# Squares of a norm summed on VectorE before the product with ones, and one key projection placed earlier

## The chip, the cores and the metric

The kernel runs on one core of a Trainium2 chip. The metric is the device time of one execution in microseconds (us), as the median of several runs. The engines have short names in the rows: PE is TensorE, PEld its weight loads, DVE is VectorE, ACT is ScalarE, POOL is GpSimd, SP is SyncE, which issues most DMAs.

## The reference

The whole program is one step of a hybrid decoder layer on 1024 prompt tokens and 64 sample tokens: RWKV-7 heads and attention heads side by side, a hierarchical mixture of experts, a gate and a last norm. The change touches only its first stage: the norm of the input and the first columns of the input projection.

```python
def _rmsnorm(x, g):
    xf = x.astype(jnp.float32)
    y = xf * lax.rsqrt(jnp.mean(xf * xf, axis=-1, keepdims=True) + RMS_EPS)
    return (y * g.astype(jnp.float32)).astype(x.dtype)
...
    u = _rmsnorm(h, norm_mix)
    proj = u @ w_in
    P = proj[..., :RWKV_PROJ]
...
    k = Pm[..., C:2 * C]
...
    xw = Pm[..., o:o + DECAY_LORA]
...
    w = -jax.nn.softplus(-(w0 + jnp.tanh(xw) @ w2)) - 0.5
```

## The kernel before

The program is a row of blocks, one for each stage, and every engine goes through a barrier between two blocks. The first block is `inputs`, the second `rwkv`. The order on each engine is written out by hand: an engine takes its instructions in program order, and `wait_ge` on a semaphore holds it and all that stands behind.

`inputs` works on the transposed input `g.uT`, 128 partitions by 8 slices `k` of 1024 features by 1088 tokens, in three chunks of tokens (`CHUNKS`: 352, 352 and 384 columns). In the profile this tile has the name `h`, since it lies in the memory of `g.h`, and all PSUM banks are `banks`. Each chunk goes through these steps:

- SP loads the chunk in two halves of four slices each (L107), with `wl`, the low-rank columns of the projection (L110), between the second and the third chunk, and then the weights of the key projection first of three (L117) and the constants (L119).
- ACT squares each slice (`squares`, L139) into `sq`, a ring of four buffers. A square from the fifth on waits until the matmul four before it has read its buffer (L138).
- PE multiplies each square by a matrix of ones and adds the eight slices up in bank `n` (`sums`, L179): 8 matmuls for a chunk, 24 in all. The result has the sum in every partition. Each of these f32 matmuls, and each of the others of this stage, is two MATMUL records and two LDWEIGHTS records in the trace.
- DVE takes the mean (L218), ACT the square root (`root`, L144), DVE the reciprocal (L220) and eight products in place, one for each slice (L224), each of which raises `normed`.
- PE makes the low-rank product (`lora`, L185, bank 3 + `n`), slice by slice as `normed` allows. ACT copies it out (`out`, L74), and DVE mixes neighbouring tokens (`shift`, L228 and L230).

PE's order before is `sums(0)`, `sums(1)`, `lora(0)`, `sums(2)`, `lora(1)`, `lora(2)`, then the last 32 low-rank columns of all chunks (the tail, L198, bank 6), then the key projection of the three chunks (L206, banks 0 to 2, which `sums` used before). Behind it stands the block's end and the next block's first matmul (L514). DVE's order is `norm(0)`, `norm(1)`, `norm(2)`, each with its mean, reciprocal and eight products in a row, and then the shifts.

## Time and profile before

| | us |
|---|---|
| median of 3 runs | 1588.3 |
| lowest and highest run | 1587.68, 1589.41 |
| profiled execution, its time | 1594.11 |
| profiled execution, its span | 1592.0 |
| stage `inputs`, first record of PE to end of its last | 8.22 to 60.34 |

The mean granted clock of TensorE in the profiled execution was 0.979 of full speed. A row of a timeline has the start in us, the length in us, the engine, line and operation, the tiles and the number of instructions merged in it. In brackets stands the idle time ahead of it and what ended it.

### The profile page before, as it was taken

The numbers are of one execution on the slowest core, as the hardware profiler recorded it, in microseconds if no ns is written. First come the engines' busy times: TensorE is split into PE (matmuls) and PEld (weight loads), VectorE is DVE, ScalarE is ACT, GpSimd is POOL, SyncE is SP. The second block draws the span as 40 slices with busy tenths as digits, with TensorE's granted clock in tenths as the row PEclk, the third lists the DMA queues.
The fourth block names the chain that finished last, engine by engine and source line by source line (L and its number), as shares of the span: only waits on it lengthen the run. The fifth ranks groups of instructions, "written<-read, shape, count | busy, mean of one in ns | idle before, by whom it ended". The sixth has DMA issues, their size and how long they took to land. (4 is left out here: it accounts for less than half of the span.)

```text
span 1592.0 us, 31627 instructions
## 1 busy us (share of the span) xinstructions
PE 1490.5 (94%) x13470; PEld 1005.8 (63%) x13470; DVE 639.8 (40%) x1476; ACT 465.4 (29%) x974; POOL 53.8 (3%) x57
## 2 busy tenths in 40 slices
PE   7898999999999988999999999999999999995996
PEld 4566676676676565777676755556868777662442
DVE  5445455544553245244343533237341111103654
ACT  4513435435432335223140411122111111111444
POOL 0000000000000000000000000000100101002100
PEclk9999999999999999999999999999999999996999
DMA  5100100200110128345342583024989999994221
GB/s 204 30 28 2 42 17 16 71 17 20 41 45 9 44 81 308 148 161 187 115 179 110 189 321 127 27 83 171 390 338 374 381 372 377 377 360 158 95 80 46
DMA packets 57560, 244.42 MB, mean 154 GB/s; under 512 B 8173, under 2 KB 18631, under 8 KB 47687
## 3 DMA queue, kind: packets, MB, share of 16 engines
q1 hardware_dynamic: 46871, 205.96, 34.7%
q0 software_dynamic: 6176, 22.02, 4.4%
q10 hardware_dynamic: 4368, 14.36, 2.3%
q8 instruction: 109, 1.79, 0.5%
q14 instruction: 36, 0.29, 0.1%
HBM read 209.25 MB, written 29.73 MB: 150 GB/s over the span
## 5 line engine op out<-in xcount | busy, mean ns | idle before, releaser
L494 PE MATMUL banks<-h,w 128*128 128x352 f32 (+1 forms) x528 | 179.0, 485 | 0.0
L494 PEld LDWEIGHTS banks<-h,w 128*128 128x128 f32 x528 | 97.7, 194 | 54.4 <-issue 4.6
L2094 PEld LDWEIGHTS banks<-cache,we 128*128 128x128 f32 x1088 | 123.4, 192 | 11.8 <-issue 7.2
L2094 PE MATMUL banks<-cache,we 128*128 128x96 f32 (+1 forms) x1088 | 124.7, 275 | 3.4 <-DVE cache L2432 3.4
L2432 DVE COPY cache<-banks 128x512 f32<-128x512 f32 (+1 forms) x54 | 31.6, 627 | 220.1 <-PE banks L2073 219.9
L2710 PE MATMUL banks<-we,unT 128*128 128x512 f32 x256 | 114.0, 603 | 1.4 <-DVE unT L2661 1.4
L2016 PE MATMUL banks<-cache,mixed 128*128 128x512 f32 x256 | 111.5, 593 | 1.0 <-PEq L1386 1.0
L1445 PE MATMUL banks<-h,w 128*128 128x352 f32 (+1 forms) x288 | 88.4, 469 | 0.0
L2710 PEld LDWEIGHTS banks<-we,unT 128*128 128x128 f32 x256 | 48.9, 194 | 60.3 <-issue 58.6
L2016 PEld LDWEIGHTS banks<-cache,mixed 128*128 128x128 f32 x256 | 48.0, 190 | 58.5 <-issue 58.5
L2116 PE MATMUL banks<-we,gated 128*96 128x512 f32 (+2 forms) x192 | 79.5, 595 | 0.0
L1445 PEld LDWEIGHTS banks<-h,w 128*128 128x128 f32 x288 | 54.5, 190 | 32.2
L1458 PEld LDWEIGHTS banks<-w,h 128*128 128x128 f32 (+1 forms) x576 | 65.6, 186 | 10.9 <-issue 8.9
L1458 PE MATMUL banks<-w,h 128*128 128x128 f32 (+1 forms) x576 | 69.2, 277 | 2.8 <-PEq L384 2.4
L1754 DVE CUSTOM_DVE_ANT_0 score<-banks,count 128x512 f32<-128x512 f32 (+3 forms) x96 | 50.9, 555 | 28.8 <-PE banks L1487 28.4
L2186 ACT ACTIVATE cache<-banks 128x512 f32<-128x512 f32 (+1 forms) x54 | 29.2, 592 | 106.9 <-PE banks L2116 106.9
L1498 PE MATMUL banks<-ident,score 128*128 128x128 f32 x288 | 41.2, 279 | 11.0 <-ACT pT L1610 5.8
L1649 ACT ACTIVATE score<-score,ntop 128x128 f32<-128x128 f32 (+7 forms) x64 | 48.9, 767 | 2.1 <-DVE ntop L1761 1.5
L2223 ACT ACTIVATE gated<-banks 128x192 f32<-128x192 f32 (+1 forms) x22 | 7.8, 354 | 140.7 <-PE banks L2094 140.7
L2116 PEld LDWEIGHTS banks<-we,gated 128*96 128x96 f32 (+2 forms) x192 | 28.0, 165 | 29.9 <-issue 29.7
L1635 ACT ACTIVATE vt<-banks 128x512 f32<-128x512 f32 (+3 forms) x16 | 6.5, 408 | 136.2 <-PE banks L1458 136.2
L541 PE MATMUL banks<-h,w 128*128 128x352 f32 (+1 forms) x96 | 42.4, 527 | 2.8 <-DVE xb L1187 2.2
(434 smaller groups left out, 2478.2 us busy)
## 6 DMA issues: line engine op xcount, KB each, us to landing
we<-in_weg SPq DMA_DIRECT2D x24, 1024.0 KB
we<-in_weu SPq DMA_DIRECT2D x24, 1024.0 KB
we<-in_wed SPq DMA_DIRECT2D x24, 1024.0 KB
cache<-in_kcj SPq DMA_DIRECT2D x4, 5120.0 KB, 15.9
cache<-in_vcj SPq DMA_DIRECT2D x4, 5120.0 KB, 15.6
cache<-in_weg SPq DMA_DIRECT2D x8, 1024.0 KB
cache<-in_weu SPq DMA_DIRECT2D x8, 1024.0 KB
cache<-in_wed SPq DMA_DIRECT2D x8, 1024.0 KB
```

Of the source, the lines that this page charges most:

```text
L494: mm = pe.matmul(out[:, 0:w], w3[:, KIND[q], kd, :], g.uT[:, kd, a:a + w], start=(kd == 0), stop=(kd == KD - 1))
L541: mm = pe.matmul(bank[4 + at_ % 3][:, 0:w], wqkv[:, kd, i, :], g.uT[:, kd, a:a + w], start=(kd == 0), stop=(kd == KD - 1))
L1445: mm = pe.matmul(bank[QK[i][n]][:, 0:w], w3[:, k, i, :], g.uT[:, k, a:a + w], start=(k == 0), stop=(k == KD - 1))
L1458: mm = pe.matmul(bank[b][0:rows, 128 * (t - t0):128 * (t - t0) + 128], g.uT[:, k, 128 * t:128 * t + rows], w3[:, k, 2, :], start=(k == 0), ...
L1498: mm = pe.transpose(bank[x % 2][:, 128 * (b - b0):128 * (b - b0) + 128], score[:, i % 2, hh, 128 * b:128 * b + 128], g.ident[:, :])
L1649: act.activation(score[:, i % 2, hh, 0:n], score[:, i % 2, hh, 0:n], ACT.Exp, bias=ntop[:, u % 4:u % 4 + 1], accum_out=total[:, u:u + 1]). ...
L1754: dve.tensor_tensor_reduce(out=score[:, i % 2, hh, 512 * b:512 * b + w], in0=bank[4 + 2 * hh + (b if i >= 4 else i % 2)][:, 0:w], in1=coun ...
L2016: mm = pe.matmul(bank[2 * part + i][:, :], rows[:, k, 128 * t:128 * t + 128], wo[:, J * part + k, 512 * i:512 * i + 512], start=(k == 0), ...
L2094: mm = pe.matmul(bank[6 + u % 2][:, 128 * (2 * a + f):128 * (2 * a + f) + CAPS[e]], weights[load_of[e] % NW][a][:, k, 128 * f:128 * f + 12 ...
L2116: mm = pe.matmul(bank[2 * (u % 2) + c][64 * i:64 * i + CAPS[e], :], hT[u % 2][:, f, 64 * i:64 * i + CAPS[e]], weights[load_of[e] % NW][2][ ...
L2432: last = dve.tensor_copy(xT[u % 2][:, 4 * c:4 * c + 4, 0:n], bank[4 + c][:, :].rearrange("p (k q) -> p k q", k=4)[:, :, 0:n])
L2710: mm = pe.matmul(bank[4 + 2 * (t % 2) + i][:, :], uT[:, t % 2, k, :], wp[:, k, 512 * i:512 * i + 512], start=(k == 0), stop=(k == KD - 1))
```

## The change

Three things are changed, all of them in `inputs`. `sq` has eight buffers in place of four, one for each slice of a chunk. On DVE a new step `add(n, half)` adds the squares of four slices to one: two additions (L220 of the new kernel), a drain, and a third (L222), which raises the new semaphore `added`. PE's `sums` then has two matmuls for a chunk in place of eight, 6 in all, each of which waits for `added`. ACT squares in groups of four, and waits for the chunk before to be summed half by half. On DVE the mean is taken out of `norm`, and means and additions are placed between the norms. On PE the key projection is a function `keys(n)`: `keys(0)` stands behind `sums(2)` and in front of `lora(1)`, `keys(1)` and `keys(2)` stand where all three stood. The wait for `meaned` ahead of the key projection is gone.

```diff
@@ -133,10 +133,9 @@
                     for k in ks:
                         if k % 4 == 0:
                             act.wait_ge(x_in[2 * n + k // 4], 16)
-                        m = KD * n + k
-                        if m >= 4:
-                            act.wait_ge(summed, m - 3)
-                        act.activation(sq[:, m % 4, 0:w], g.uT[:, k, a:a + w], ACT.Square).then_inc(squared, 1)
+                        if n and k % 4 == 0:
+                            act.wait_ge(summed, 2 * (n - 1) + k // 4 + 1)
+                        act.activation(sq[:, k, 0:w], g.uT[:, k, a:a + w], ACT.Square).then_inc(squared, 1)
 
                 def root(n):
                     a, w = CHUNKS[n]
@@ -148,12 +147,12 @@
                     raw_out(act, bank[3 + n], n, raw[0]).then_inc(evac, 1)
 
                 squares(0, range(KD))
-                squares(1, range(3))
+                squares(1, range(4))
                 root(0)
-                squares(1, range(3, KD))
-                squares(2, range(3))
+                squares(1, range(4, KD))
+                squares(2, range(4))
                 root(1)
-                squares(2, range(3, KD))
+                squares(2, range(4, KD))
                 out(0)
                 root(2)
                 out(1)
@@ -173,10 +172,9 @@
             def _(pe):
                 def sums(n):
                     a, w = CHUNKS[n]
-                    for k in range(KD):
-                        m = KD * n + k
-                        pe.wait_ge(squared, m + 1)
-                        pe.matmul(bank[n][:, 0:w], g.ones[:, :], sq[:, m % 4, 0:w], start=(k == 0), stop=(k == KD - 1)).then_inc(summed, 1)
+                    for half in range(2):
+                        pe.wait_ge(added, 2 * n + half + 1)
+                        pe.matmul(bank[n][:, 0:w], g.ones[:, :], sq[:, 4 * half, 0:w], start=(half == 0), stop=(half == 1)).then_inc(summed, 1)
 
                 def lora(n):
                     a, w = CHUNKS[n]
@@ -185,12 +183,20 @@
                         mm = pe.matmul(bank[3 + n][:, 0:w], wl[:, k, 0:128], g.uT[:, k, a:a + w], start=(k == 0), stop=(k == KD - 1))
                     mm.then_inc(done, 1)
 
+                def keys(n):
+                    a, w = CHUNKS[n]
+                    for k in range(KD):
+                        mm = pe.matmul(bank[n][:, 0:w], g.w3[:, 128 * (KD + k):128 * (KD + k) + 128], g.uT[:, k, a:a + w], start=(k == 0), stop=(k == KD - 1))
+                    mm.then_inc(g.sems["early"]["k_mm"], 1)
+
                 pe.wait_ge(params, 32)
                 sums(0)
                 sums(1)
                 pe.wait_ge(w_in, 16)
                 lora(0)
                 sums(2)
+                pe.wait_ge(g.sems["early"]["w3_k"], 16)
+                keys(0)
                 lora(1)
                 lora(2)
                 for k in range(KD):
@@ -198,13 +204,8 @@
                         mm = pe.matmul(bank[6][32 * n:32 * n + 32, 0:w], wl[:, k, 128:160], g.uT[:, k, a:a + w], start=(k == 0), stop=(k == KD - 1))
                         if k == KD - 1:
                             mm.then_inc(tail, 1)
-
-                pe.wait_ge(g.sems["early"]["w3_k"], 16)
-                pe.wait_ge(meaned, 3)
-                for n, (a, w) in enumerate(CHUNKS):
-                    for k in range(KD):
-                        mm = pe.matmul(bank[n][:, 0:w], g.w3[:, 128 * (KD + k):128 * (KD + k) + 128], g.uT[:, k, a:a + w], start=(k == 0), stop=(k == KD - 1))
-                    mm.then_inc(g.sems["early"]["k_mm"], 1)
+                keys(1)
+                keys(2)
 
             @block.vector
             def _(dve):
@@ -212,10 +213,21 @@
                 mu = (g.prm[:, c:c + 1], g.prm[0:32, c + 1:c + 2])
                 blocks = lambda x: x.rearrange("p (b t) -> p b t", b=NB)
 
+                def add(n, half):
+                    w, k = CHUNKS[n][1], 4 * half
+                    for i in (0, 2):
+                        dve.wait_ge(squared, KD * n + k + i + 2)
+                        dve.tensor_tensor(sq[:, k + i, 0:w], sq[:, k + i, 0:w], sq[:, k + i + 1, 0:w], ALU.add)
+                    dve.drain()
+                    dve.tensor_tensor(sq[:, k, 0:w], sq[:, k, 0:w], sq[:, k + 2, 0:w], ALU.add).then_inc(added, 1)
+
+                def mean(n):
+                    a, w = CHUNKS[n]
+                    dve.wait_ge(summed, 2 * (n + 1))
+                    dve.tensor_scalar(rstd[:, a:a + w], bank[n][:, 0:w], 1.0 / D, RMS_EPS, ALU.mult, ALU.add).then_inc(meaned, 1)
+
                 def norm(n):
                     a, w = CHUNKS[n]
-                    dve.wait_ge(summed, KD * (n + 1))
-                    dve.tensor_scalar(rstd[:, a:a + w], bank[n][:, 0:w], 1.0 / D, RMS_EPS, ALU.mult, ALU.add).then_inc(meaned, 1)
                     dve.wait_ge(rooted, n + 1)
                     dve.reciprocal(rstd[:, a:a + w], rstd[:, a:a + w])
                     dve.drain()
@@ -244,8 +256,18 @@
                     dve.memset(raw[i][:, 0:1], 0.0)
                 dve.memset(ends[:, 1, :], 0.0)
                 dve.wait_ge(params, 32)
-                for n in range(3):
-                    norm(n)
+                add(0, 0)
+                add(0, 1)
+                mean(0)
+                add(1, 0)
+                norm(0)
+                add(1, 1)
+                mean(1)
+                add(2, 0)
+                norm(1)
+                add(2, 1)
+                mean(2)
+                norm(2)
                 dve.wait_ge(evac, 2)
                 shift(0, 0, 704).then_inc(first, 1)
                 dve.wait_ge(evac, 3)
@@ -2831,7 +2853,7 @@
 
 NAMES = dict(
     early="s_const k_mm w3_r w3_k w3_v wwa_in0 edges",
-    inputs="x0 x1 x2 x3 x4 x5 squared summed meaned rooted normed w_in done evac tail tail_evac first mixed mixed_b params",
+    inputs="x0 x1 x2 x3 x4 x5 squared added summed meaned rooted normed w_in done evac tail tail_evac first mixed mixed_b params",
     rwkv="wwa_in1 wg_in0 wg_in1 s0_in0 s0_in1 v_mm r_mm w_mm a_mm g_mm k_ev v_ev r_ev w_ev a_ev g_ev "
                  "ends a_cum a_kk a_sq a_ss a_max a_root a_rec a_nb a_exp a_k a_bk a_v a_rkr a_ar1 a_query "
                  "b_am b_init b_slot b_free0 b_free1 b_z b_zev b_x b_xev b_t b_tev "
```

The hunks left out set the shape of `sq` to `[128, 8, 384]` and add the semaphore's name.

On PE, at the start of the program, these rows stood before, from `sums(0)` (L179, tiles `sq,ones`) to `lora(2)` (L185, tile `wl`):

```order
L179 MATMUL banks<-sq,ones 128x352 [waits inputs_squared,inputs_params]
L179 MATMUL banks<-sq,ones 128x352 [waits inputs_squared] x15
L185 MATMUL banks<-h,wl 128x352 [waits inputs_normed,inputs_w_in]
L185 MATMUL banks<-h,wl 128x352 [waits inputs_normed] x7
L179 MATMUL banks<-sq,ones 128x384 [waits inputs_squared] x8
L185 MATMUL banks<-h,wl 128x352 [waits inputs_normed] x8
L185 MATMUL banks<-h,wl 128x384 [waits inputs_normed] x8
```

And these stand there now: `sums` is L177, `lora` L183, `keys` L189 (tile `w`).

```order
L177 MATMUL banks<-sq,ones 128x352 [waits inputs_added,inputs_params]
L177 MATMUL banks<-sq,ones 128x352 [waits inputs_added] x3
L183 MATMUL banks<-h,wl 128x352 [waits inputs_normed,inputs_w_in]
L183 MATMUL banks<-h,wl 128x352 [waits inputs_normed] x7
L177 MATMUL banks<-sq,ones 128x384 [waits inputs_added] x2
L189 MATMUL banks<-h,w 128x352 [waits early_w3_k]
L189 MATMUL banks<-h,w 128x352 x7
L183 MATMUL banks<-h,wl 128x352 [waits inputs_normed] x8
L183 MATMUL banks<-h,wl 128x384 [waits inputs_normed] x8
```

The sixteen products with ones of the first two chunks are four, the eight of the third are two, and the eight matmuls of `keys(0)` have moved from behind the tail to a place behind the third chunk's products with ones.

On DVE, `norm(0)` and the start of `norm(1)` before:

```order
L218 TENSOR_SCALAR rstd<-banks 128x352 [waits inputs_summed,inputs_params]
L220 RECIPROCAL rstd<-rstd 128x352 [waits inputs_rooted]
L224 SCALAR_TENSOR_TENSOR h<-h,prm,rstd 128x352 x8
L218 TENSOR_SCALAR rstd<-banks 128x352 [waits inputs_summed]
L220 RECIPROCAL rstd<-rstd 128x352 [waits inputs_rooted]
L224 SCALAR_TENSOR_TENSOR h<-h,prm,rstd 128x352 x8
```

And now, from the mean of the first chunk to the eight products of the second (additions L220 and L222, mean L227, reciprocal L232, products L236):

```order
L227 TENSOR_SCALAR rstd<-banks 128x352 [waits inputs_summed]
L220 TENSOR_TENSOR sq<-sq 128x352 [waits inputs_squared] x2
L222 TENSOR_TENSOR sq<-sq 128x352
L232 RECIPROCAL rstd<-rstd 128x352 [waits inputs_rooted]
L236 SCALAR_TENSOR_TENSOR h<-h,prm,rstd 128x352 x8
L220 TENSOR_TENSOR sq<-sq 128x352 [waits inputs_squared] x2
L222 TENSOR_TENSOR sq<-sq 128x352
L227 TENSOR_SCALAR rstd<-banks 128x352 [waits inputs_summed]
L220 TENSOR_TENSOR sq<-sq 128x384 [waits inputs_squared] x2
L222 TENSOR_TENSOR sq<-sq 128x384
L232 RECIPROCAL rstd<-rstd 128x352 [waits inputs_rooted]
L236 SCALAR_TENSOR_TENSOR h<-h,prm,rstd 128x352 x8
```

The additions of the second chunk's second half stand behind the eight products of the first chunk, and those of the third chunk's first half in front of the reciprocal of the second. Those of its second half follow the eight products of the second.

## Rows read from the trace of the kernel before

**Rows 1.** The page: span, and busy time of TensorE and VectorE

```profile
span 1592.0 us, 31627 instructions
...
PE 1490.5 (94%) x13470; PEld 1005.8 (63%) x13470; DVE 639.8 (40%) x1476; ACT 465.4 (29%) x974; POOL 53.8 (3%) x57
```

**Rows 2.** Timeline of TensorE (PE): start us, us, line, count, idle before

```profile
8.22 8.23 PE L179 MATMUL banks<-sq,ones 128*128 128x352 f32 x22 [8.22 <-ACT sq L139]
16.86 3.23 PE L179 MATMUL banks<-sq,ones 128*128 128x352 f32 x10 [0.41 <-ACT sq L139]
19.92 4.90 PE L185 MATMUL banks<-h,wl 128*128 128x352 f32 x16
24.66 5.32 PE L179 MATMUL banks<-sq,ones 128*128 128x384 f32 x16
29.82 10.41 PE L185 MATMUL banks<-h,wl 128*128 128x352 f32 x32
40.16 5.36 PE L198 MATMUL banks<-h,wl 128*32 128x352 f32 x48
45.45 14.89 PE L206 MATMUL banks<-h,w 128*128 128x352 f32 x48
...
64.60 5.00 PE L494 MATMUL banks<-h,w 128*128 128x352 f32 x16
74.03 3.88 PE L471 MATMUL banks<-headsel,mixed 128*128 128x2 f32 x18 [4.43 <-ACT mixed L959]
```

**Rows 3.** Timeline of VectorE (DVE), first chunk

```profile
14.79 0.52 DVE L218 TENSOR_SCALAR rstd<-banks 128x352 f32<-128x352 f32 x1 [11.68 <-PE banks L179]
16.46 2.35 DVE L220 RECIPROCAL rstd<-rstd 128x352 f32<-128x352 f32 x1 [1.14 <-ACT rstd L144]
18.90 4.05 DVE L224 SCALAR_TENSOR_TENSOR h<-h,prm,rstd 128x352 f32<-128x352 f32 x8
```

**Rows 4.** Timeline of ScalarE (ACT)

```profile
7.58 1.65 ACT L139 ACTIVATE sq<-h 128x352 f32<-128x352 f32 x4 [2.44 <-DMA h<-in_xT]
9.83 0.50 ACT L139 ACTIVATE sq<-h 128x352 f32<-128x352 f32 x1 [0.60 <-DMA h<-in_xT]
10.94 0.50 ACT L139 ACTIVATE sq<-h 128x352 f32<-128x352 f32 x1 [0.61 <-PE banks L179]
...
14.63 1.28 ACT L144 ACT_TABLE_LOAD   x1
...
50.39 1.11 ACT L170 ACTIVATE sg<-lmix_b 32x1088 f32<-32x1088 f32 x1 [0.96 <-DVE lmix_b L240]
```

**Rows 5.** Groups by form, 0 to 61 us: count | busy us, mean ns

```profile
L224 DVE SCALAR_TENSOR_TENSOR h<-h,prm,rstd 128x352 f32<-128x352 f32 x16 | 8.1, 580 | 0.2
...
L228 DVE TENSOR_TENSOR ldiff_a<-raw_a 128x704 f32<-128x704 f32 x1 | 0.9, 884 | 0.0
...
L228 DVE TENSOR_TENSOR ldiff_a<-raw_a 128x320 f32<-128x320 f32 x1 | 0.5, 493 | 1.3 <-ACT raw_a L77 1.3
```

**Rows 6.** Timeline of TensorE's weight loads (PEld), at the start

```profile
10.11 0.34 PEld L179 LDWEIGHTS banks<-sq,ones 128*128 128x128 f32 x1 [0.25 <-issue]
10.70 0.34 PEld L179 LDWEIGHTS banks<-sq,ones 128*128 128x128 f32 x1 [0.25 <-issue]
11.26 4.63 PEld L179 LDWEIGHTS banks<-sq,ones 128*128 128x128 f32 x16 [0.22 <-issue]
```

**Rows 7.** Stretches: length, busy (count) by engine, granted clock, DMA, GB/s

```profile
69.60:72.00 2.40, 0.01 (x1) 0.00 (x0) 1.98 (x6) 2.31 (x5) 0.00 (x0) 1.00 0.00 0
...
73.00:74.00 1.00, 0.00 (x0) 0.00 (x0) 0.30 (x1) 1.00 (x2) 0.00 (x0) 0.50 0.00 0
...
77.84:82.70 4.86, 4.86 (x9) 2.83 (x9) 0.87 (x4) 0.22 (x1) 0.00 (x0) 0.50 0.00 0
```

**Rows 8.** Line 117, loads of three projections: ns, first and last start; landing

```profile
L117 SPq DMA_DIRECT2D w<-in_wrkv x3: 432/432/580, 14.2 to 15.3; - x3
...
DMA to landing us min/median/max: 7.4/8.1/9.0
```

More of the change, by code:

```diff
@@ L88, in inputs @@
         bank = g.bank
-        sq, rstd = sb("sq", [128, 4, 384]), sb("rstd", [128, T])
+        sq, rstd = sb("sq", [128, 8, 384]), sb("rstd", [128, T])
         wl = sb("wl", [128, KD, LORA])
@@ L96, in inputs @@
         x_in = [sem(f"x{i}") for i in range(6)]
-        squared, summed, meaned, rooted, normed, w_in, done, evac, tail, tail_evac, first, mixed, mixed_b, params = (
+        squared, added, summed, meaned, rooted, normed, w_in, done, evac, tail, tail_evac, first, mixed, mixed_b, params = (
             sem(n) for n in NAMES["inputs"][6:])
```

## The prediction

> **What bounds the kernel now.** I read the page first. TensorE is busy for 94% of a span of 1592.0 us and VectorE for 40% [rows 1], but those are means over all stages, and the change touches the first 60 us alone. So I read TensorE's timeline of that stage next. It is one row of work from 8.22 us to 45.45 + 14.89 = 60.34 us, in which the only idle time that the timeline shows is 0.41 us [rows 2]. In this stage, as the kernel stands, TensorE is the bound, and 48 of its records are the products with ones (22 + 10 + 16). VectorE's and ScalarE's timelines then show what feeds it: mean, square root, reciprocal and eight products of the first chunk follow one another from 14.79 to 18.90 + 4.05 = 22.95 us [rows 3], and ScalarE's last work of the stage ends at 50.39 + 1.11 = 51.50 us, 8.84 us before TensorE's [rows 4]. The block ends with TensorE, so what TensorE's last record gains or loses here, the whole program gains or loses.
>
> **What is removed from TensorE.** Of 48 records 12 stay, two for each of 6 matmuls. At full pace a record of 352 columns takes 4.90 / 16 = 0.31 us as a merged row and one of 384 columns 5.32 / 16 = 0.33 us [rows 2]. So 24 x 0.31 + 12 x 0.33 = 11.4 us of work go. That would be the gain if TensorE stayed the bound.
>
> **What is added to VectorE.** 18 additions and 6 drains. The trace has additions and subtractions of two f32 tiles at 493 ns for 320 columns and 884 ns for 704 [rows 5], which is 1.02 ns a column, hence 0.526 us for 352 and 0.558 us for 384. Neighbours without a wait between them overlap: eight products of 580 ns each [rows 5] take 4.05 us [rows 3], so each but the last counts (4.05 - 0.58) / 7 = 0.496 us, 0.084 us less than its length. A drain costs 0.09 us (16.46 + 2.35 = 18.81, the next starts at 18.90) [rows 3]. One `add` is then 0.44 + 0.526 + 0.09 + 0.526 = 1.58 us for 352 columns and 1.68 us for 384.
>
> **What a product with ones costs when it comes alone.** At the start, weight loads follow each other in 0.59 us (10.11, 10.70), and from 11.26 us sixteen take 4.63 us, 0.29 us each [rows 6]. The same half pace stands with a granted clock of 0.50, the 1.2 GHz level, from 77.84 to 82.70 us [rows 7]. The second matmul's squares buffer was released for ScalarE at 10.94 us [rows 4]. That matmul is the third and fourth record, which start at 8.22 + 2 x 0.586 = 9.39 us, so a matmul at half pace takes 1.53 us from start to release. The first four halves come one at a time with pauses between them, so I take this value for each of them.
>
> **The order decides.** What is in a row on an engine can't be passed. `sums(1)` needs the fourth `added`. The addition that raises it stands on VectorE behind the eight products of the first chunk. `sums(2)` needs the sixth, and that stands behind the eight products of the second. Behind `sums(1)` on TensorE wait `lora(0)` and everything else, behind `sums(2)` waits `keys(0)`, though its own inputs are long there: the first chunk is normed and its weights, issued at 14.2 us, land within 9.0 us [rows 8]. So TensorE now follows VectorE's chain, which I add up from the first square:
>
> - Squares 1 to 4 end at 7.58 + 1.65 = 9.23 us [rows 4]. The second addition starts there, the third ends 0.526 + 0.09 + 0.526 us later, at 10.40. TensorE sums the half from 10.45 to 11.98.
> - Squares 5 to 8 start when their load lands, at 9.83 us [rows 4], and end at 11.48. Two more additions: 12.65. TensorE: 12.7 to 14.2. The mean starts at 14.2 in place of 14.79 [rows 3].
> - ScalarE squares the second chunk's first half from 11.98 to 13.65. The table load, 1.28 us [rows 4], follows, and the root starts at 14.95, ready by 15.45. VectorE meanwhile adds that half, 14.65 to 16.2, and the reciprocal starts at 16.2, against 16.46 before [rows 3]. 2.35 + 0.09 + 4.05 us on, the eight products end at 22.7.
> - `add(1, 1)`: 24.2. TensorE, idle since about 17.8, ends `sums(1)` at 25.75. The mean starts at 25.8.
> - Mean (0.52 less the overlap), `add(2, 0)`, reciprocal and eight products: 0.44 + 1.6 + 2.35 + 0.09 + 4.05 = 8.5 us, 34.3. `add(2, 1)` ends at 35.95.
> - TensorE takes the last half of `sums(2)` from 36.0 and, 0.6 us later, `keys(0)`.
>
> Behind that point nothing is gated: `keys(0)` and `lora(1)` give VectorE some 10 us, and the last norm (mean, root, reciprocal, products: under 9 us by [rows 3, 4]) is through when `lora(2)` begins. The work left is what TensorE did before from 29.82 to 60.34 us, 30.5 us, in another order [rows 2]. So at full clock the stage ends at 36.0 + 0.6 + 30.5 = 67.1 us, against 60.34: **6.8 us later**. ScalarE's end follows the tail by 51.50 - 45.45 = 6.05 us [rows 2, 4], and two key projections of some 10 us cover that.
>
> **The clock.** `lora(0)` starts at 25.4 and ends at 31.1 to 32.0, according to how long it is at half pace; the first half of `sums(2)` follows, then TensorE stands for 3.3 to 4.2 us. The trace has one such pause here: it stopped at 64.60 + 5.00 = 69.60 us and started again at 74.03 [rows 2]. The granted clock was 1.00 up to 72 us and 0.50 from 73 us on [rows 7], so it fell 2.4 to 3.4 us after the stop. A pause like mine makes it fall more often than not. Getting back took 3.04 us of work at the start (8.22 to 11.26) [rows 2, 6] and 4.86 us after the pause [rows 7]. At half pace half of that is lost: 1.5 to 2.4 us, and I take 1.9. Low end 0, if the clock doesn't fall; a gain is excluded, since the trace has no level above 1.00.
>
> **Other edits.** Eight buffers free ScalarE from waiting for single matmuls, which is in the chain above. The load of the third chunk is no bound: TensorE had squares of it at 24.66 us before [rows 2], and the chain wants them at 26.2. The dropped wait for `meaned` costs nothing and gives nothing, since TensorE comes there later than the mean in either kernel. The bytes moved and the queues are the same.
>
> **A rule of the skill.** Eight products of 580 ns in 4.05 us show an overlap of 0.084 us each [rows 3, 5]. The Trainium skill ("VectorE: DVE Perf Modes", section "The DRAIN you can't avoid") says that the next operation doesn't start until the engine's pipeline is empty. By that the additions would count their full length, and the sum above would be about 1.0 us more (some twelve places of 0.084 us on the chain); the rows decide for 6.8. The same page's "Rules for kernel authors" advises to keep the count of VectorE operations low, which speaks against this change: 18 more of them are what the chain above pays.
>
> **Forecast.** 6.8 + 1.9 = 8.7 us more. The profiled execution has a span of 1592.0 and a time of 1594.11 us, so it would become 1600.7 and 1602.8; it lies 5.8 us above the median of the runs, and the difference is carried over to the median: 1588.3 + 8.7 = **1597.0 us**. Chance 0.56, in a range of 1595.8 to 1598.5.
>
> **Rivals.**
> - *The clock holds.* The pause before the last half of `sums(2)` is short enough. 1588.3 + 6.8 = 1595.1 us. For it: 3.3 us is inside the 2.4 to 3.4 us that the fall took. Against it: most of my span of 3.3 to 4.2 lies above. Chance 0.25.
> - *A longer chain.* The additions don't overlap (1.0 us) and the clock takes 4.86 us to come back (2.4 us): 6.8 + 1.0 + 2.4 = 10.2, 1598.5 us and up to 1600. For it: waits stand between the additions, and the overlap is read from products without waits. Chance 0.11.
> - *The pause is filled.* If the key projection really covered the wait for the sixth `added`, 3.3 to 4.2 us of it would be done there: 6.8 - 3.8 = 3.0, 1591.3 us, just inside no change. That is what the move reads like; against it stands the order, with `keys(0)` behind `sums(2)`. Chance 0.04.
> - *TensorE stays the bound,* the faster side. It decides at the second half of `sums(1)`: the fourth `added` would have to be there by 19.1 us, where the first product arrives for `lora(0)`, and the sixth by 24.6. Then `lora(0)` runs from 19.15 to 24.05, `sums(2)` takes 1.2, and the 30.5 us left end at 55.8: 4.5 us less, 1583.8 us. For it: only 0.41 us of idle time on TensorE in the stage before. Against it: 4.1 us of products and 2.35 us of reciprocal in front of the fourth `added`. Chance 0.04.
>
> **How the numbers follow.** The likeliest case gives 1597.0. The chances of the first three cases are 0.92, all slower by over 0.2% (3.2 us, about what a measurement of this kernel can tell from no change). "Same" is the filled pause, 0.04, and faster is 0.04. The range has to leave out no more than 0.2. It goes from 1593.5 (the held clock less 1.6 us, for an error of a few tenths in each of some ten links and for runs that spread over 1.7 us) to 1600.0 (the longer chain, its upper end).
>
> **What would show it.** In the profile after: TensorE idle from about 17.8 to 24.2 us with the wait put down to VectorE's addition in `sq` (L222), and again for 3 to 4 us until about 36.0; `keys(0)` (L189) from 36.6; the mean of the first chunk at 14.2, its reciprocal at 16.2, the eight products of the second ending near 34.3; end of TensorE's stage at 67 without and 69 us with a fallen clock, which the granted clock between 35 and 41 us tells; every later stage as long as before. A fourth `added` before 20 us, or a start of `keys(0)` before 32 us, would prove the chain wrong. A stage of 69 us with an unchanged total would mean that a later wait had slack, which I see nowhere, since the blocks follow each other through barriers.

## The result, and the profile after

| | before | after |
|---|---|---|
| median of 20 runs each | 1589.61 us | 1593.49 us |
| ratio of the runs, 95% interval | | 1.0028 (1.0016 to 1.0041) |
| profiled execution, its span | 1592.0 us | 1596.2 us |
| end of TensorE's row in `inputs` | 60.34 us | 60.12 + 10.16 = 70.28 us |

The kernel is slower by 0.28%, which is 4.4 us of 1590, with an interval of 2.5 to 6.5 us. One of the 20 executions before took 1941.56 us; the ratio leaves it out. The forecast was 8.7 us more. In the stage itself the profile shows 9.9 us more, so about 5.5 us of that don't reach the end.

The page of the kernel after, against [rows 1]: TensorE has 36 matmul records fewer (two for each of 18 matmuls), and the span is 4.2 us longer.

```profile
span 1596.2 us, 31578 instructions
...
PE 1488.0 (93%) x13434; PEld 1002.7 (63%) x13434; DVE 649.3 (41%) x1494; ACT 464.9 (29%) x974; POOL 54.9 (3%) x57
```

TensorE's timeline of the stage, with the columns of [rows 2]. The products with ones (L177) are twelve records that come two at a time, alone, with pauses of up to 6.33 us put down to VectorE's third addition (L222). `lora(0)` starts its merged row at 26.30 us, against 19.92 before, and the key projection (L189) stands behind a pause of 3.72 us.

```profile
10.81 1.51 PE L177 MATMUL banks<-sq,ones 128*128 128x352 f32 x2 [10.81 <-DVE sq L222]
...
17.09 1.54 PE L177 MATMUL banks<-sq,ones 128*128 128x352 f32 x2 [2.08 <-DVE sq L222]
24.96 1.54 PE L177 MATMUL banks<-sq,ones 128*128 128x352 f32 x2 [6.33 <-DVE sq L222]
26.30 5.99 PE L183 MATMUL banks<-h,wl 128*128 128x352 f32 x16
32.12 0.81 PE L177 MATMUL banks<-sq,ones 128*128 128x384 f32 x2
36.65 1.65 PE L177 MATMUL banks<-sq,ones 128*128 128x384 f32 x2 [3.72 <-DVE sq L222]
38.09 6.91 PE L189 MATMUL banks<-h,w 128*128 128x352 f32 x16
44.84 10.06 PE L183 MATMUL banks<-h,wl 128*128 128x352 f32 x32
...
60.12 10.16 PE L189 MATMUL banks<-h,w 128*128 128x352 f32 x32
```

VectorE's timeline, against [rows 3]. Mean at 15.04, two additions and the third, reciprocal at 16.95, eight products at 19.38 us: nearly the times of before. Then the additions for the fourth sum, at 23.35 us, behind those products, and those for the sixth at 34.95 us, behind the next eight. Each third addition (24.38 and 36.04 us) ends 0.05 us before TensorE's pause does. From 15.04 to 24.91 us VectorE has no idle time, and the squares for the fourth sum had been there since 16.00 + 1.64 = 17.64 us (ScalarE, last row): what they waited for was their place in VectorE's row.

```profile
15.04 0.53 DVE L227 TENSOR_SCALAR rstd<-banks 128x352 f32<-128x352 f32 x1 [1.63 <-PE banks L177]
15.48 0.95 DVE L220 TENSOR_TENSOR sq<-sq 128x352 f32<-128x352 f32 x2
...
16.95 2.35 DVE L232 RECIPROCAL rstd<-rstd 128x352 f32<-128x352 f32 x1
19.38 4.06 DVE L236 SCALAR_TENSOR_TENSOR h<-h,prm,rstd 128x352 f32<-128x352 f32 x8
23.35 0.96 DVE L220 TENSOR_TENSOR sq<-sq 128x352 f32<-128x352 f32 x2
24.38 0.53 DVE L222 TENSOR_TENSOR sq<-sq 128x352 f32<-128x352 f32 x1
...
34.95 1.02 DVE L220 TENSOR_TENSOR sq<-sq 128x384 f32<-128x384 f32 x2
36.04 0.56 DVE L222 TENSOR_TENSOR sq<-sq 128x384 f32<-128x384 f32 x1
```

```profile
16.00 1.64 ACT L138 ACTIVATE sq<-h 128x352 f32<-128x352 f32 x4
```

The stretches around the second pause, with the columns of [rows 7]. The granted clock falls in the slice from 35 us, 2.4 us or so after TensorE stopped at 32.12 + 0.81 = 32.93 us, is 0.50 (the 1.2 GHz level) up to 42 us, and TensorE is back at work from 36.65 us. Up to about 28 us of this profile the column reads 1.00 although the lengths show half pace (a product with ones of 1.54 us, against 0.86 at full pace in e11 below), so there this text goes by the lengths.

```profile
35.00:36.00 1.00, 0.00 (x0) 0.00 (x0) 0.96 (x3) 0.00 (x0) 0.00 (x0) 0.66 0.00 0
36.00:37.00 1.00, 0.35 (x1) 0.35 (x2) 0.56 (x1) 0.00 (x0) 0.00 (x0) 0.50 0.00 0
...
41.00:42.00 1.00, 1.00 (x3) 0.66 (x2) 1.00 (x1) 0.00 (x0) 0.00 (x0) 0.50 0.00 0
42.00:43.00 1.00, 1.00 (x4) 0.57 (x3) 0.93 (x3) 0.00 (x0) 0.00 (x0) 0.93 0.00 0
```

### The profile page after: what moved, and what is told of

The parts are those of the page before. It is cut to its first block and busy times, and to the rows that moved or that the text cites. A ratio compares the mean times of both kernels' runs of the same rounds, so it can differ in the third digit from the quotient of the medians.

```text
span 1596.2 us, 31578 instructions
## 1 busy us (share of the span) xinstructions
PE 1488.0 (93%) x13434; PEld 1002.7 (63%) x13434; DVE 649.3 (41%) x1494; ACT 464.9 (29%) x974; POOL 54.9 (3%) x57
```

## The experiments

There were two questions: whether VectorE's order is what the stage pays, and where the 5.5 us go that the stage loses and the program doesn't. Each kernel was timed against the kernel before on the same chip; the sets e1 to e4, e5 to e8, e9 to e11 and e12 ran on different chips, so between sets only the ratios are compared. "Next block" is the start of VectorE's first instruction behind the stage (L1307 of the kernel before, L1329 after); "stop" is the longest idle time of TensorE between 440 and 475 us that the list of waits puts down to issue.

| kernel | edit | next block, us | stop, us | ratio (interval) |
|---|---|---|---|---|
| before, first profile | none | 60.67 | 1.9 | |
| e10 | before again | 61.68 | 1.6 | 0.9998 (0.9983 to 1.0013) |
| e8 | before, storage only | 61.64 | 1.6 | 0.9982 (0.9962 to 1.0001) |
| e5 | before, key projection moved | 60.91 | 1.9 | 0.9996 (0.9979 to 1.0013) |
| e2 | before, 16 more matmuls | 71.83 | 2.3 | 1.0061 (1.0037 to 1.0085) |
| after, first profile | the change | 70.61 | 0.3 | 1.0028 (1.0016 to 1.0041) |
| e1 | the change again | 71.27 | 0.4 | 1.0014 (0.9995 to 1.0033) |
| e6 | additions alone | 69.66 | 0.7 | 1.0031 (1.0012 to 1.0050) |
| e3 | key projection first | 65.48 | 0.4 | 0.9973 (0.9957 to 0.9989) |
| e4 | and additions early | 61.52 | 0.4 | 0.9953 (0.9934 to 0.9973) |
| e12 | e4 again | 61.67 | 0.4 | 0.9967 (0.9948 to 0.9986) |
| e7 | e4, 18 tiny matmuls | 65.83 | 1.6 | 1.0029 (1.0013 to 1.0045) |
| e9 | the change, 18 tiny matmuls | 69.37 | 1.9 | 1.0060 (1.0036 to 1.0085) |
| e11 | e4, 16 warming matmuls | 60.46 | 1.8 | 1.0009 (0.9990 to 1.0029) |

### e1: the changed kernel again

> The changed kernel unaltered, for a second profile and a second set of times. In its first profile TensorE's stage ended at 70.28 us against 60.34 (+9.94 us), but the span grew by 4.2 us and the median ratio was 1.0028 (+4.4 us). Theory A (the stage's loss is carried to the end, and the rest is chance of single executions: where the granted clock falls later, and idle times put down to issue, 3.7 us before against 0.5 us after): stage end 67.5 to 70.5 us again, the stages behind it longer or shorter than before's by some us from profile to profile, without a fixed sign. Theory B (a later wait has slack and gives about 5 us back each time): stage end near 70 us again and the distance shrinks to 4 to 5 us at the same places.

The next block starts at 71.27 us, and the ratio is 1.0014. So the stage's loss is there again, 10.6 us by these rows, and the end's again much smaller (here the interval includes no change). Chance of one execution is not the reason.

### e2: the same delay without the change

```diff
+                for i in range(16):
+                    pe.matmul(bank[7][:, 0:384], g.ones[:, :], g.uT[:, i % KD, 704:1088], start=(i == 0), stop=(i == 15))
```

> The kernel before with 16 more f32 matmuls of 384 columns at the end of TensorE's work in the stage, into a bank that nothing reads (extra work, the outputs are the same). They are back to back behind the key projection, so the clock stays up: 32 records of 0.324 us, +10.4 us on the stage's end, without any other edit. Theory A: the total grows by 10.4 us, 1.0065. Theory B (slack behind the stage): the total grows by 5 to 6 us, 1.0035.

The next block starts 10 to 11 us later and the total grows by 0.61%, 9.7 us. A delay of the stage is carried to the end, and theory B (a later wait with slack, 1.0035) falls, though its value lies just below the interval of six executions (1.0037 to 1.0085). What the change gains behind the stage it gains through something else that it does.

### e3: the key projection fills the wait

```diff
-                sums(2)
                 pe.wait_ge(g.sems["early"]["w3_k"], 16)
                 keys(0)
+                sums(2)
                 lora(1)
```

> The changed kernel with one swap on TensorE: the first chunk's key projection in front of the third chunk's products with ones, so that it fills the wait for the sixth sum of squares. Theory (VectorE's order gates TensorE): no pause of 3.7 us and no fall of the clock there, lora(1) starts near 38.2 us in place of 44.84, the stage ends near 63.7 us in place of 70.28, so 6.6 us less than the changed kernel and 3.3 us more than before (1.002). Rival (the loss is in the added VectorE work or in the first sums, not in this wait): the stage ends within 1 us of 70.3.

TensorE's timeline has no pause behind `lora(0)`: the key projection runs from 33.67 us, both halves of `sums(2)` from 38.41 us, and `lora(1)` starts at 39.70 us, against 44.84 with the change.

```profile
25.20 1.54 PE L177 MATMUL banks<-sq,ones 128*128 128x352 f32 x2 [6.33 <-DVE sq L222]
26.54 7.30 PE L183 MATMUL banks<-h,wl 128*128 128x352 f32 x16
33.67 4.90 PE L189 MATMUL banks<-h,w 128*128 128x352 f32 x16
38.41 1.45 PE L177 MATMUL banks<-sq,ones 128*128 128x384 f32 x4
39.70 10.08 PE L183 MATMUL banks<-h,wl 128*128 128x352 f32 x32
...
54.99 10.16 PE L189 MATMUL banks<-h,w 128*128 128x352 f32 x32
```

The stage ends at 54.99 + 10.16 = 65.15 us, 5.1 us before the changed kernel's 70.28 where 6.6 were expected. The first products with ones came no earlier and `lora(0)` took 7.30 us here, 1.3 more than in the changed kernel's profile, since more of it ran at half pace. The wait, with the fall of the clock in it, is the cause of that part. The surprise is the total: with a stage that is still 4 to 5 us longer than before, the kernel is 0.27% faster.

### e4 and e12: the additions in front of the norm

```diff
                 add(1, 0)
-                norm(0)
                 add(1, 1)
+                norm(0)
                 mean(1)
                 add(2, 0)
-                norm(1)
                 add(2, 1)
+                norm(1)
                 mean(2)
                 norm(2)
```

(on top of the edit of e3)

> As the last one, and on VectorE the additions of the second half of the next chunk stand in front of the norm instead of behind its eight products. Same instructions, another order. Theory: the fourth sum is there near 18.8 us in place of 24.9, lora(0) starts near 21.8, the sixth near 29.1, lora(1) near 34.4, the stage ends near 59.8 us: 10.5 us less than the changed kernel, 0.5 us less than before. Rival (the additions as such cost too much): the stage still ends above 63 us.

```profile
19.44 1.54 PE L177 MATMUL banks<-sq,ones 128*128 128x352 f32 x2 [0.60 <-DVE sq L222]
22.46 7.04 PE L183 MATMUL banks<-h,wl 128*128 128x352 f32 x16 [1.48 <-DVE h L236]
29.34 4.90 PE L189 MATMUL banks<-h,w 128*128 128x352 f32 x16
34.08 1.45 PE L177 MATMUL banks<-sq,ones 128*128 128x384 f32 x4
35.37 10.44 PE L183 MATMUL banks<-h,wl 128*128 128x352 f32 x32
...
51.03 10.16 PE L189 MATMUL banks<-h,w 128*128 128x352 f32 x32
```

The fourth half sum starts at 19.44 us where the change had 24.96, and `lora(0)` at 22.46 us waits 1.48 us for the first product of the norm. The stage ends at 51.03 + 10.16 = 61.19 us, 9.1 us before the changed kernel's, by the same instructions in another order. 59.8 had been expected; `lora(0)` took 7.04 us at a clock that was still low. So the 18 additions don't cost the stage anything that counts in this order. Of the 9.1 us, 5.1 came with the key projection in front (e3) and another 4.0 with the additions in front of the norm; the second move without the first was not run. The ratio is 0.9953, and in a second set

> The early-additions kernel (keys first), unaltered, again: it is the only one so far that is clearly faster than the kernel before (0.9953). Theory L: stage end at 61 us as before's, no stop over 0.8 us on TensorE near 450 us, total 0.994 to 0.998. Rival (its median was luck): 0.999 to 1.000.

it is 0.9967, with the next block at 61.67 us. This version is faster than both kernels: 0.3 to 0.5% less than before.

### e5, e6 and e8: the parts alone

e5, on the kernel before, the move alone (with `keys(n)` as in the change):

```diff
                 sums(2)
+                pe.wait_ge(g.sems["early"]["w3_k"], 16)
+                keys(0)
                 lora(1)
...
-                pe.wait_ge(g.sems["early"]["w3_k"], 16)
...
-                for n, (a, w) in enumerate(CHUNKS):
...
+                keys(1)
+                keys(2)
```

> The kernel before with the second part of the change alone: the first chunk's key projection in front of lora(1). TensorE has no pause there, so the stage should end at 60.3 us as before (within 0.5). Open is what lies behind the stage: in all four kernels with the additions (the changed one twice, keys first, additions early) the rest of the program is 6 to 8 us shorter than in the kernel before and in the one with 16 more matmuls (median time less the stage's end: 1529.4 and 1528.8 against 1522.6, 1520.9 and 1523.1). Theory K (the key projection being ready early does it): total 6 us less than before, 0.996. Theory L (the place of TensorE's instructions in its stream: 18 matmuls fewer ahead of the rest of the program): here their number is unchanged, total within 2 us of before.

e6, on the changed kernel, the move undone:

```diff
                 sums(2)
-                pe.wait_ge(g.sems["early"]["w3_k"], 16)
-                keys(0)
                 lora(1)
...
+                pe.wait_ge(g.sems["early"]["w3_k"], 16)
+                keys(0)
                 keys(1)
```

> The changed kernel with its second part undone: all key projections behind the tail. The stage should end within 0.5 us of the changed kernel's 70.3 to 71.0, since keys(0) stands behind the same wait in either order: the move is worth nothing. Theory K for the rest of the program: total 10 us over before, 1.006. Theory L: as the changed kernel, 1.002 to 1.003.

e8, on the kernel before, storage and semaphore alone:

```diff
-        sq, rstd = sb("sq", [128, 4, 384]), sb("rstd", [128, T])
+        sq, rstd = sb("sq", [128, 8, 384]), sb("rstd", [128, T])
...
-        squared, summed, meaned
+        squared, added, summed, meaned
```

> The kernel before with eight buffers of squares in place of four (only four are used) and one more semaphore that nothing waits for, so that memory and semaphore numbers are those of the changed kernel, and no instruction of the engines' work is another. Theory S (addresses or semaphore numbers make the rest of the program shorter): total 6 us less, 0.996. Theories K and L: within 2 us of before.

The move alone is worth nothing (0.9996), with additions or without: e6 has 1.0031. Its next block starts at 69.66 us, about 1 us before the changed kernel's 70.61 and 71.27, where no more than 0.5 had been expected, because its clock was low for a shorter time (below). Theory K falls. e8 has 0.9982 with an interval from 0.9962 to 1.0001, between theory S and no change, so its time alone decides nothing; its TensorE has the stop of which the next runs tell, as the kernel before has. What is left is what the kernels with additions have in common.

e6 shows something else. Its pause was shorter, 2.69 us, and TensorE was at work again at 36.72 us. In its stretches the clock still reads 1.00 from 34 to 36 us, 0.87 in the slice from 36 and 0.50 from 38 us: it fell after TensorE had gone on, and was up again before 42 us (0.78 over 40 to 42).

```profile
33.22 0.81 PE L177 MATMUL banks<-sq,ones 128*128 128x384 f32 x2
36.72 0.94 PE L177 MATMUL banks<-sq,ones 128*128 128x384 f32 x2 [2.69 <-DVE sq L222]
37.47 11.75 PE L183 MATMUL banks<-h,wl 128*128 128x352 f32 x32
```

```profile
34.00:36.00 2.00, 0.03 (x1) 0.00 (x0) 2.00 (x5) 0.00 (x0) 0.00 (x0) 1.00 0.00 0
36.00:38.00 2.00, 1.28 (x3) 0.80 (x4) 0.90 (x3) 0.00 (x0) 0.00 (x0) 0.87 0.00 0
38.00:40.00 2.00, 2.00 (x5) 1.22 (x4) 1.41 (x2) 0.52 (x1) 0.00 (x0) 0.50 0.00 0
```

### e7 and e9: the instructions put back

A row of the first profile shows what theory L could be about. TensorE stops inside a run of 64 small matmuls (L731), whose inputs are all there, from 453.24 + 0.56 to 455.69 us:

```profile
453.24 0.56 PE L731 MATMUL banks<-mixed,xb 64*64 64x64 f32 x20
455.69 0.39 PE L731 MATMUL banks<-mixed,xb 64*64 64x64 f32 x11 [1.88 <-issue]
```

The changed kernel has no such stop. It has 18 matmuls fewer ahead of that place. e7 puts 18 back into the first wait of e4, as shown here; e9 puts 8 in front of `sums(0)` of the changed kernel and 10 in front of the second half of `sums(1)`.

```diff
+                for i in range(18):
+                    pe.matmul(bank[7][:, 0:1], g.ones[:, :], g.ones[:, 0:1], start=(i == 0), stop=(i == 17))
                 sums(0)
```

> The kernel with early additions and, in TensorE's first wait of the stage, 18 more matmuls of a single column into a bank that nothing reads (extra work, the outputs are the same). They are hidden there, so the stage ends at 61 us as without them, but TensorE's stream has as many matmuls ahead of the rest of the program as before the change. Theory L: the 6 to 8 us behind the stage come back, total within 2 us of before. Theory K or any other cause in what the additions do: total 0.995 of before, as without the 18.

The 36 records were not hidden: they took 7.84 us, 0.22 us each although only one column wide, and the first halves came late.

```profile
8.09 7.84 PE L194 MATMUL banks<-ones 128*128 128x1 f32 x36 [8.09 <-DMA prm<-in_prm]
15.79 2.69 PE L177 MATMUL banks<-sq,ones 128*128 128x352 f32 x4
```

The next block starts 4.3 us later than in e4. The total is 0.76% over e4's and 0.62% over e12's, 12 and 10 us by the ratios, of which 4 are the stage. The stop is there, 1.6 us. For e9 I spread them:

> The changed kernel with 18 more matmuls of one column, which nothing reads, in TensorE's pauses of the stage: 8 before the first half sum, 10 in the pause of 6.3 us before the fourth (0.22 us a record, so 3.5 and 4.4 us; in the early-additions kernel with 18 in one place they took 7.84 us and were not hidden). The stage should end where the changed kernel's does, 70.3 to 71.0 us, at most 1 us later. Theory L (the later stop of TensorE near 455 us of 1.6 to 2.3 us, put down to issue, is there when as many instructions stand ahead as before the change, and the rest is 3.4 us longer): the stop is back, 1.5 us or more, and the total is 3 to 4 us over the changed kernel, 1.005 of before. Rival (the stop is chance, or goes with the additions): no stop over 0.8 us there, total as the changed kernel's, 1.002.

They delay nothing now: the first half sum follows them at 11.47 us, between the 10.56 and 11.73 us of the profiles of e6 and e1, and the others wait for VectorE again. The stage ends at 58.88 + 10.16 = 69.04 us, 1.2 us earlier than with the change; as in e6 the clock was low for a shorter time.

```profile
8.03 3.58 PE L194 MATMUL banks<-ones 128*128 128x1 f32 x16 [8.03 <-DMA prm<-in_prm]
...
18.20 4.27 PE L194 MATMUL banks<-ones 128*128 128x1 f32 x20
...
58.88 10.16 PE L189 MATMUL banks<-h,w 128*128 128x352 f32 x32
```

The total is 1.0060, 5.1 us more than the changed kernel's 1.0028 and 7.3 more than e1's 1.0014, though the stage is shorter; 3 to 4 us had been expected. (These executions spread widely, 1589.8 to 1607.6 us, so the size is rough.) The stop is back too. The list of waits of TensorE from 440 to 475 us, first of e9, then of e10, then of e12:

```profile
PE banks L763 <- issue: 1.9, 1, 1.9
```

```profile
PE banks L731 <- issue: 1.8, 2, 1.6
```

```profile
PE banks L739 <- issue: 0.4, 1, 0.4
```

> The kernel before, unaltered, for a second profile. Theory L: the stop on TensorE near 455 us is there again, 1.5 us or more, and the stretch from the stage's end to the third stage is as in the kernels with as many matmuls (609.6 us without further falls of the clock). Rival (chance): no stop. Median 1.000.

e10 has the stop again. It is in all eight profiles with as many matmuls ahead of it as before, 16 more (e2) or 2 fewer (e11, below): 1.6 to 2.3 us. It is in none of the six with 18 fewer (0.3 to 0.7 us). No other counts were tried. The median of e10 is that of the kernel before.

What the stop waits for can be seen in the DMA part of the page. A queue named instruction (q8) moves 109 packets and 1.79 MB in the first profile, 16.4 KB each. Whose instructions a packet holds the profile doesn't tell. Such packets land at 440, 453 and 456 us, with a load of 1.5 MB (weights of the attention's projections, issued at 447.67 us) between the first two. Both queues in the slice 453 to 454 us (packets, MB, share of the 16 engines):

```profile
q1 hardware_dynamic: 149, 0.16, 43.8%
q8 instruction: 1, 0.02, 5.8%
```

The same pair stands at the tail of this load in all 14 profiles (in e10 at 448 to 449 us). The record of the packet starts at 453.33 us and lasts 0.93 us, and TensorE goes on at 455.69, 1.4 us after its end; in the eight profiles with the stop this distance is 1.2 to 1.5 us. In the six others the packet comes with the tail of the load too, and TensorE doesn't run dry. That fits a fetch of instructions queued behind the load, on which TensorE stands only when its position in the stream makes it need the packet then. Shown is that the stop goes with the count of instructions ahead. That TensorE waits for this packet is read from the steady distance, and that the load delays it from where the two lie; moving the load was not tried, so this part is open. The Trainium skill ("Runtime: NRT & Kernel Launch", section "Instruction fetch mechanics") says that instructions are streamed in blocks of 16 KiB by a DMA queue of the engine, and calls the cost of crossing from one block to the next mostly hidden. The packet size agrees; the stop of 1.6 to 2.3 us is where it isn't hidden.

### e11: a clock that is up in time

```diff
+                idle(8, 128)
                 sums(0)
+                idle(4, 128)
                 sums(1)
+                idle(4, 128)
```

(`idle(m, w)` is `m` matmuls of ones by `w` columns of ones into bank 7, on top of e4)

> The early-additions kernel (keys first) with 16 more matmuls of ones by ones, 128 columns, that nothing reads, in TensorE's pauses of the first 22 us, to have the clock at its upper level for the half sums and for lora(0), which took 7.04 us instead of 4.90. If the clock rises by 20 us, lora(0) is 2.1 us shorter and two half sums on VectorE's chain 0.6 us each: stage end near 58 us against 61.2. By theory L the 16 matmuls bring the stop back near 450 us: total 3 us less for the stage and 3 us more for the stop, 0.995 as without. Rival (the pauses leave the clock low all the same): stage end 61 us or later, total 0.997.

```profile
16.20 0.86 PE L177 MATMUL banks<-sq,ones 128*128 128x352 f32 x2 [1.19 <-DVE sq L229]
18.38 1.54 PE L177 MATMUL banks<-sq,ones 128*128 128x352 f32 x2 [1.32 <-DVE sq L229]
19.71 1.87 PE L194 MATMUL banks<-ones 128*128 128x128 f32 x8
21.42 4.96 PE L183 MATMUL banks<-h,wl 128*128 128x352 f32 x16
...
39.32 5.43 PE L183 MATMUL banks<-h,wl 128*128 128x384 f32 x16 [2.19 <-DVE h L243]
```

```profile
18.00:19.00 1.00, 0.62 (x1) 0.50 (x2) 1.00 (x2) 0.97 (x3) 0.00 (x0) 0.50 1.06 367
```

A half sum takes 0.86 us here and `lora(0)` 4.96 us, so the clock was up for both. Between them it was down: the fourth half sum took 1.54 us, and the granted clock reads 1.00 over 17 to 18 us and 0.50 over 18 to 21, though TensorE's pauses since 12 us had been 1.2 to 1.3 us long. Yet the stage ends at 49.97 + 10.16 = 60.13 us, only 1.1 us earlier, since TensorE now comes too early for the third norm and waits 2.19 us for its products. The stop is 1.8 us and the ratio 1.0009, where 0.995 had been expected: against e4 and e12 the stage is 1.1 us shorter and the total 9 and 7 us longer, so the 16 matmuls cost far more behind the stage than the 3 us that were put down for them. As the best version e4 stands.

## Why the prediction was right or wrong

- **What bounds the stage, and that the order decides: right.** The pauses of TensorE are put down to L222, 6.33 us before the fourth sum and 3.72 us before the sixth. e3 takes the second away and gets 5.1 us, e4 both and gets 9.1 us.
- **The chain: right, 0.7 us early.** Forecast 14.2, 16.2, 22.7, 24.2 and 36.0 us for mean, reciprocal, end of products, fourth and last half sum; measured 15.04, 16.95, 23.44, 24.96 and 36.65 us. All of the difference is there at the first mean. The input's halves let ScalarE start at 7.84 and 10.59 us against 7.58 and 9.83 [rows 4], and that varies from profile to profile. (The 1.53 us taken for a product with ones is 1.55 by the prediction's own rows, 10.94 - 9.39; 1.51 to 1.54 were measured.)
- **Additions: right.** Two of 0.53 us take 0.95 us (15.48 us row), so they overlap by 0.11 us, and a step from the first start to the last end (23.35 to 24.38 + 0.53) takes 1.56 us for 1.58 forecast. The rule that an operation waits for an empty pipeline, which the prediction cited from the Trainium skill ("VectorE: DVE Perf Modes", section "The DRAIN you can't avoid"), doesn't hold for these rows. The same section says that an operation which isn't held starts earlier; the prediction left that out.
- **The clock: right, and dearer.** It fell in the second pause and stayed low until 42 us, 5.5 us of work at half pace, so the loss was 2.7 us where 1.9 were taken (2.4 at most). From profile to profile it varies: by the same reckoning 3.1 us in e1 and 1.7 in e6 and e9. In all four profiles with that pause, of 2.42 to 3.72 us, it fell, in two of them (e6, e9) only after TensorE had restarted. A chance of 0.25 for a clock that holds looks too high.
- **The stage: right.** 9.9 us more against 8.7: the chain 0.7 and the clock 0.8 over, the rest of the work 0.2 under.
- **The median: the step that failed is "every later stage as long as before"**, with the difference "carried over to the median". For a stage of 69 us with an unchanged total the prediction had only one reading, slack in a later wait; e2 rules that out. What the runs showed in its place has three parts.
  - In the medians, what lies behind the stage is shorter where 18 matmuls are fewer. The ratio's difference times 1590 us, less the delay of the next block against 61.2 us (mean of the two profiles of before), is -5.0, -7.9, -3.6, -8.6, -7.8 and -5.7 us for the changed kernel, e1, e6, e3, e4 and e12, and -0.9, -0.4, -3.3, 0.0, +1.3 and +2.1 us for e2, e5, e8, e7, e9 and e11: -6.4 and -0.2 us on average, with e6 and e8 close together. So 6.2 us go with the count of matmuls.
  - The profiles alone show less: from the next block's first instruction to the program's last the eight take 1521.2 us on average and the six 1517.8, 3.4 us less, and the two groups overlap (1515.5 to 1528.0 and 1512.8 to 1522.3). Of these 3.4 us 2.7 lie in the second stage, the one with the stop.
  - Of the 6.2 us the profiles explain about half. The stop and smaller idle times put down to issue are 3.1 us in the eight and 1.1 in the six, 2 us of the 6.2, and falls of the clock within 4 us behind the stop, in four of the eight, cost about another 1 us on average. The rest, some 3 us, is not found in the profiles and stays open. Two sources of chance hide it: the expert stage alone takes 501 to 508 us, and ahead of the stop the clock was low for 10.2 us in eight profiles and for 13.7 or 17.1 in six, which makes that stretch some 1 to 6 us longer and differs between two profiles of one kernel (17.1 us in the first of before, 10.2 in e10).
- **The measured time,** 1593.49 us, lies on the lower edge of the range (1593.5 to 1600.0) and below the likeliest case's own, 1595.8 to 1598.5. That it comes that near is luck: the median of before had moved from 1588.3 to 1589.61, and on the 1588.3 that the forecast started from, 4.4 us more would be 1592.7, outside the range. Slower by over 0.2% was given 0.92, and the first set has it (0.28%); e1, the same kernel, has 0.14%. The size came through a cause that the text didn't have: 9.9 us lost in the stage, 5.5 us won behind it.
- **The move of the key projection: right.** It reads like work that fills the pause, but stands behind it. e5 and e6 show it to be worth nothing in that place, e3 what it gives one line higher.

## What to carry to other kernels

When an engine takes over part of another's work, look at what stands in front of the new work in its own order, not at its length: the same instructions end the stage at 70.3 us or at 61.2, by their order on VectorE and TensorE alone (before: 60.3). Work that is to fill a wait has to stand before that wait in its engine's row. And when a stage's gain or loss doesn't arrive in the total, look for stops that no semaphore explains, and count the instructions ahead of them. To tell such a shift from the change itself, put back as many harmless instructions as were removed and time again: here 1.0028 became 1.0060, with a stage that was 1.2 us shorter.

## What the runs showed of the hardware that was not expected

- TensorE stops for 1.6 to 2.3 us among ready matmuls near 449 to 462 us when as many matmuls as in the kernel before, 2 fewer or 16 more stand ahead, and for 0.3 to 0.7 us with 18 fewer. A packet of the instruction queue lands at the end of a 1.5 MB load each time, and where TensorE stops, it goes on 1.2 to 1.5 us after that packet.
- The granted clock can fall after TensorE has started again: in e6 TensorE went on at 36.72 us, and the clock read 0.87 over 36 to 38 us and 0.50 over 38 to 40 us. In e11 it read 0.50 over 18 to 21 us though no pause of TensorE since 12 us had been longer than 1.32 us.
- A product with ones of a single column cost 0.22 us a record at half pace (36 in 7.84 us in e7), about as much as one of 128 columns (8 in 1.87 us in e11, where the granted clock reads 0.50), so in these rows tiny matmuls were no free filler.
